# Two arms with the same program, chosen on each engine by the parity of the core's number

### What is the reference?

```python
def reference(...):
    for layer in range(DEPTH):
        if layer % 2 == 0:
            fq, fk, fv, fz, logf_p, sq, sk, sv, sz = ab_project(rmsnorm(hp, norm0_g), w_in0, b_forget)
            fo = fox_prompt(fq, fk, fv, logf_p)
            so = sb_prompt(sq, sk, sv)
            mix = jnp.concatenate([fo * jax.nn.silu(fz), so * jax.nn.silu(sz)], axis=-1)
            hp = hp + jnp.einsum('bsn,nd->bsd', mix, w_out0)
...
        else:
            u, v, z = c_project(rmsnorm(hp, norm1_g), w_in1, sgu_ln_g, sgu_ln_b)
            mixed = spatial_mix(v.reshape(Bp, S_ // C_CHUNK, C_CHUNK, C_WIDTH), w_sp, b_sp).reshape(Bp, S_, C_WIDTH)
            hp = hp + jnp.einsum('bsn,nd->bsd', u * mixed * jax.nn.silu(z), w_out1)
...
    y_prompt = rmsnorm(hp, final_g)
```

### What was edited?

The body of each engine's block becomes a named function. Each engine then reads the number of the core it runs on, takes it modulo two, and runs that function in the `If` arm or in the `Else` arm. The arms hold the same instructions, so each engine's stream is in memory twice, and an execution goes through one of the two.

```diff
-        @block.tensor
-        def _(pe):
+        def pe_program(pe):
             for g in range(-1, 8):
                 pe_window(pe, g)
             join(pe, 1)
...
-        @block.sync
-        def _(sp):
+        def sp_program(sp):
             for g in range(-1, 8):
                 sp_window(sp, g)
...
             sp.wait_ge(s_vo, 128)
             sp.wait_ge(s_yo, 144)
+
+        def by_role(eng, program):
+            with eng.If(eng.partition_id() % 2 == 0):
+                program(eng)
+            with eng.Else():
+                program(eng)
+
+        @block.tensor
+        def _(pe):
+            by_role(pe, pe_program)
...
+        @block.sync
+        def _(sp):
+            by_role(sp, sp_program)
```

More of the change, by code:

```diff
@@ L2253, in _, with act_program @@
             pe_out1(pe)
-        @block.scalar
-        def _(act):
+        def act_program(act):
             act_constants(act)
@@ L2263, in _, with dve_program @@
             act_out1(act)
-        @block.vector
-        def _(dve):
+        def dve_program(dve):
             for g in range(-1, 8):
@@ L2272, in _, with pool_program @@
             dve_out1(dve)
-        @block.gpsimd
-        def _(pool):
+        def pool_program(pool):
             load_first_slabs(pool)
@@ L2296, in _ @@
             sp.wait_ge(s_yo, 144)
+        def by_role(eng, program):
[6 more added lines that the diff above has]
+            by_role(pe, pe_program)
+        @block.scalar
+        def _(act):
+            by_role(act, act_program)
+        @block.vector
+        def _(dve):
+            by_role(dve, dve_program)
+        @block.gpsimd
+        def _(pool):
+            by_role(pool, pool_program)
+        @block.sync
+        def _(sp):
+            by_role(sp, sp_program)
     return nc
```

### Where does the old version spend its time?

How to read it: one execution, slowest core, us unless ns; L and a number is a source line. 1 busy time by engine, 2 the same in 40 slices (tenths; PEclk the granted TensorE clock), 3 DMA queues, 4 the chain that set the end, 5 groups by cost and what they waited for, 6 DMA issues and landing times.

```text
span 2229.0 us, 51299 instructions; the slowest of 8 cores (2218.5 to 2229.0 us)
## 1 busy us (share of the span) xinstructions
PE 2140.0 (96%) x18056; PEld 1505.2 (68%) x18056; DVE 692.4 (31%) x1475; ACT 788.8 (35%) x2269; POOL 458.3 (21%) x659
## 2 busy tenths in 40 slices
PE   4799999999999999999899999999999999999998
PEld 4666767667677777777644888876666666655564
DVE  4752323232113444444544210043321221211114
ACT  3426556565655434343521455540000000001111
POOL 1013333333332111110010011153223332210000
PEclk9899999999999999999999999999999999999999
DMA  9843534444344655547974444445445544436354
GB/s 230 224 78 53 97 74 90 78 68 88 68 87 86 119 92 106 105 78 137 195 183 139 105 70 70 77 62 96 86 76 93 92 72 77 76 62 148 87 121 161
DMA packets 107391, 228.82 MB, mean 103 GB/s; under 512 B 16784, under 2 KB 42000, under 8 KB 101392
## 3 DMA queue, kind: packets, MB, share of 16 engines
q0 software_dynamic: 63936, 142.63, 39.8%
q1 hardware_dynamic: 40176, 80.53, 11.4%
q10 hardware_dynamic: 3040, 2.39, 0.4%
HBM read 331.35 MB, written 36.77 MB: 165 GB/s over the span
## 4 chain that ended last, share of the span: by engine, by line
PE 91%; DMA 3%; ACT 2%; issue 2%; DVE 2%; POOL 0%; ACTq 0%; DVEq 0%; POOLq 0%; SPq 0%
PE bank L1946 21%; PE bank L825 16%; PE bank L812 13%; PE bank L1882 10%; PE bank L2186 10%; PE bank L1661 4%; PE bank L1117 1%; PE bank L1248 1%; PE bank L1202 1%; PE bank L1399 1%; DMA arena<-w_in 1%; PE bank L1319 1%; DMA o_sv<-arena 1%; PE bank L838 1%; PE bank L1066 1%
## 5 line engine op out<-in xcount | busy, mean ns | idle before, releaser
L1946 PE MATMUL bank<-arena 128*128 128x368 bf16 (+1 forms) x3072 | 477.6, 317 | 0.0
L825 PE MATMUL bank<-arena 128*128 128x256 bf16 (+1 forms) x3584 | 422.7, 275 | 18.1 <-DMA arena<-w_in 5.5
L1946 PEld LDWEIGHTS bank<-arena 128*128 128x128 bf16 x3072 | 297.9, 98 | 169.3
L825 PEld LDWEIGHTS bank<-arena 128*128 128x128 bf16 x3584 | 349.4, 99 | 75.3 <-issue 21.9
L812 PE MATMUL bank<-arena 128*128 128x368 bf16 (+3 forms) x1792 | 307.4, 326 | 1.9 <-DVE arena L922 1.9
L812 PEld LDWEIGHTS bank<-arena 128*128 128x128 bf16 x1792 | 163.4, 98 | 120.4 <-issue 4.6
L1882 PE MATMUL bank<-arena 128*128 128x256 bf16 x2048 | 226.1, 273 | 0.0
L2186 PE MATMUL bank<-arena 128*128 128x448 bf16 (+2 forms) x1280 | 222.5, 337 | 0.0
L1882 PEld LDWEIGHTS bank<-arena 128*128 128x128 bf16 x2048 | 199.4, 98 | 24.6 <-issue 0.4
L503 POOL DMA_DIRECT2D arena<-w_in x192 | 105.0, 562 | 500.9 <-PE bank L1879 246.0
L1992 ACT ACTIVATE arena<-bank 128x368 bf16<-128x368 f32 (+1 forms) x96 | 38.5, 473 | 439.9 <-PE bank L1946 439.9
(11 more groups left out here) (202 smaller groups left out, 2244.8 us busy)
## 6 DMA issues: line engine op xcount, KB each, us to landing
arena<-w_in POOLq DMA_DIRECT2D x320, 256.0 KB, 8.2
arena<-xall SPq DMA_DIRECT2D x24, 1024.0 KB, 11.0
arena<-w_out POOLq DMA_DIRECT2D x12, 896.0 KB, 16.4
arena<-csk POOLq DMA_DIRECT2D x16, 512.0 KB, 5.6
arena<-csv POOLq DMA_DIRECT2D x16, 512.0 KB, 6.9
arena<-cfk POOLq DMA_DIRECT2D x16, 512.0 KB, 7.6
arena<-cfv POOLq DMA_DIRECT2D x16, 512.0 KB, 9.7
arena<-w_out POOLq DMA_DIRECT2D x8, 1024.0 KB, 17.0
```

The source lines that it names most:

```text
L825: ins = pe.matmul(out=bk[0:rows, 0:264 if n == 1 else 256], lhsT=hT[:, c, t0:t0 + rows], rhs=w[:, c, :], start=(c == 0), stop=(c == 15))
L1946: ins = pe.matmul(out=o, lhsT=slab[:, k, wc], rhs=h1T[:, k, t0:t1], start=(k == 0), stop=(k == 15))
```

### How long did it take before?

| what | value |
|---|---|
| time, median of 3 runs | 2232.63 us (2230.19 to 2233.93) |
| span of the profiled execution (slowest core) | 2229.0 us |
| spans of the 8 cores | 2218.5 to 2229.0 us |
| instructions in the trace | 51299 |
| TensorE matmul busy | 2140.0 us (96%) |
| TensorE weight load busy | 1505.2 us (68%) |
| VectorE busy | 692.4 us (31%) |
| ScalarE busy | 788.8 us (35%) |
| GpSimd busy | 458.3 us (21%) |
| share of the chain that ended last on TensorE | 91% |

### Faster or slower?

The kernel needs nearly the same time, 0.19% more.

After the change the kernel takes 2236.49 us (median of 20 runs, 2232.96 us for the kernel before beside it). The ratio is 1.0019, with a 95% interval of 1.0012 to 1.0026: slower by 0.12% to 0.26%. The profiled execution took 2237.58 us, and its slowest core spans 2236.0 us.

What follows compares the result with a forecast made beforehand. The prediction took TensorE, busy for 96% of the span, to bound the kernel. Read, remainder and test, refetch and end jump summed to 2.5 to 6 us, taken as 4.5 us, giving 2237.0 us, range 2232 to 2247 us.

Steps and rivals of the forecast that it cites:

- The change acts only at the start and the end, all waits between stay, and an arm that isn't run costs nothing: Each engine's stream: work is added only at its ends, nothing inside an arm moves, and the unread second arm costs nothing.
- The delay is common to all engines, paid once and in full: Kernel start: the chain soon reaches a 15.83 us weight transfer, so a delay shared by all engines adds its whole length.
- The read 1 to 2 us, the remainder and the test under 0.5 us: Start of each engine's stream: reading the core's number from memory costs 1 to 2 us, remainder and test under 0.5 us.
- The refetch behind a jump 1 to 2 us: Start, on cores taking the second arm: fetching instructions anew behind the jump costs 1 to 2 us.
- The jump at the end 0.5 to 1.5 us: End of the first arm: the jump over the second arm lies on the path and costs 0.5 to 1.5 us.
- The odd cores are the slow ones already, so nothing is hidden: Core ends: odd cores at least 2224.9 us, even at most 2222.6 us; if odd ones jump, their delay shows fully.
- The sum, 4.5 us: Whole kernel: read, test, refetch and end jump together add 2.5 to 6 us, of which 4.5 us was taken.

### Why the forecast held, and which steps of it did not

The main cause of the rise from 2232.96 to 2236.49 us is the read of the core's number and the test, about 1.8 us that are put ahead of the first transfers on every core. With these alone, a near branch and one copy of the program, the kernel took 2235.69 us (ratio 1.002, 1.001 to 1.003), the same within the intervals as the change (1.0019, 1.0012 to 1.0026). The intervals (2 to 7 us and 3 to 6 us more than before) leave room for a share of the far jump.

The cores go in pairs (0 and 1, 2 and 3, and so on), and before the change one of each pair, now the odd and now the even one, ends at 2228.6 us and the other at 2222.7 us (medians). The change makes the odd core the late one in 99% of the cases, with ends at 2231.4 and 2222.4 us. The far jump, which starts the odd cores 10 us late on GpSimd, adds nothing to the time that can be measured as long as only one core of a pair jumps. When all cores jumped the kernel took 2243.24 us (ratio 1.0042). The later end of a pair moves with the start of the core that starts first. It moved by 2.3 us with the near branch (first loads 1.7 to 2.1 us late), by 2.8 us after the change (1.6 to 1.9 us), by 3.6 us with the arms swapped, so that the even cores jump (1.5 to 1.6 us), by 4.0 us when the branch held only waits, one for the even cores and a hundred for the odd ones (2.2 to 4.9 us on the even ones), and by 8.4 us when all jumped (4.3 to 8.7 us on all). That is a comparison of runs and doesn't show by itself how it comes about.

How the late start is paid back is seen in the transfers at the start. The chain of core 4, even, before the change and after it:

```profile
1.06 6.24 DMA arena<-xall
7.38 9.99 DMA arena<-xall
...
17.81 13.70 DMA arena<-xall
```

```profile
2.65 5.30 DMA arena<-xall
8.03 8.58 DMA arena<-xall
16.68 12.56 DMA arena<-xall
```

Its first transfer starts 1.6 us later, and the third 1.1 us earlier: each transfer takes 0.9 to 1.4 us less, in a stretch in which the partner issues its first input rows only at 5.36 us and its first weights at 10.74 us. The odd core gets its part later: on core 7 the two long waits of the chain for weights took 15.45 and 13.99 us before and 14.36 and 13.25 us after. VectorE's work on core 7 ran 8.5 us behind that of before at 30 us, 5.7 us at 50 us and 3.3 us at 90 us. Core 4's was 4.2 us ahead at 90 us. These are single executions, before against after. The start is bound by transfers: the 16 DMA engines of core 4 were busy all the time from 20 to 40 us before the change (columns: window, us, then engines' busy time and instructions, granted clock, DMA share, GB/s):

```profile
20.00:40.00 20.00, 11.37 (x80) 8.89 (x81) 11.93 (x13) 7.97 (x15) 1.50 (x1) 0.83 1.02 304
```

This is what one would see if the cores of a pair shared something that these transfers need; no run here measured what it is. The Trainium skill, page "HBM Reference", section "Specifications (TRN2)", says that the two cores of a pair share the bandwidth of one stack, and that one streaming alone gets more than its half. The runs here agree as far as they go: the pairs 0 and 1, 2 and 3, 4 and 5, 6 and 7 stand out, and each gains when the other is late.

Point by point:

- *The change acts only at the start and the end, all waits between stay, and an arm that isn't run costs nothing.* Right for the work and the arm: engines' busy times are as before (TensorE 2142.1 us against 2140.0 us), and the instruction queues moved 0.1 MB more, not 3.3 MB. Wrong for the waits: core 4's transfers of input rows took 5.30, 8.58 and 12.56 us instead of 6.24, 9.99 and 13.70 us.
- *The delay is common to all engines, paid once and in full.* Wrong. It was 1.6 to 1.9 us on the cores that fall through and 4.3 to 10.7 us on those that jump, by engine. If both cores of a pair jump, GpSimd starts 6.0 to 8.7 us late and both ends move by 8 us: little or nothing is paid back. If only one jumps, it starts 8.7 to 10.7 us late and the later end of the pair moves from 2228.6 to 2231.4 us, 2.8 us.
- *The read 1 to 2 us, the remainder and the test under 0.5 us.* Right: 0.83 + 0.46 us, and some 0.2 us until the branch.
- *The refetch behind a jump 1 to 2 us.* This is the term that was mis-sized. On core 7 it was 3.8 us to SyncE's first instruction and 9.06 us to GpSimd's. The estimate was made from the transfer of one instruction packet (1.1 us), but on core 7 no transfer is issued before 6.36 us although the first five packets had started by 3.78 us, and there is a second round of packets from 7.50 us on. The Trainium skill, page "Runtime: NRT & Kernel Launch", section "Instruction fetch mechanics", says that fetching ahead is only sequential and that a taken branch beyond the two pages at hand waits for a fetch. The traces agree: a taken jump over a few instructions let GpSimd start at 3.28 us, a far one at 11.58 us.
- *The jump at the end 0.5 to 1.5 us.* It was 2.5 us, and only on the cores of the first arm, which end early anyway (2222.4 us against 2231.2 us), so it isn't in the time.
- *The odd cores are the slow ones already, so nothing is hidden.* Wrong. That was read from one execution (odd cores 2224.9 us at least, even ones 2222.6 us at most). Over 23 executions the odd cores span 2225.9 us and the even ones 2227.3 us; in each pair one core is some 6 us late, and it is the odd one half of the time. The change settles that it is always the odd one. Much was hidden: a core that would have been late by chance is late by the jump instead.
- *The sum, 4.5 us.* By the medians it was 3.5 us, by the interval of the ratio 2.7 to 5.8 us. It came near in part by luck: two errors worked against each other, a jump two and a half to six times dearer than the 1.5 us in the middle of its range, and a payback that was not in the sum; and the jump at the end, which was in the sum, is not in the time. Only the read and the test have both their size and their place right.

After the change the distance within a pair grows again late in the profiled execution: VectorE's work on core 7 is behind that of core 6 by 11.0 us at 400 us (by core 6's time), 12.8 us at 480 us, 13.4 us at 1060 us and 15.2 us at 1090 us. Both steps of 1.8 us fall where core 7's granted clock was lower. The first one, core 7 and then core 6 (columns as above):

```profile
480.00:500.00 20.00, 19.30 (x158) 11.50 (x155) 5.01 (x11) 10.54 (x32) 7.91 (x15) 0.92 0.45 70
```

```profile
480.00:500.00 20.00, 19.32 (x178) 15.04 (x178) 7.45 (x16) 9.98 (x31) 7.93 (x15) 1.00 0.90 183
```

A granted clock of 0.92 instead of 1.00 over 20 us is 1.6 us of work, about that step. TensorE had waited 1.48 us for ScalarE at 477.85 us, just before. At the second step the granted clock is 0.74 on core 7 (1080 to 1100 us) and 0.83 on core 6 at the same work (1065 to 1085 us). So of core 7's 9.7 us over the kernel before, where it was 3.3 us behind at 90 us, a part is the clock's and not the start's.

What stays open: why the clock fell at 480 us on core 7 and not on core 6, and whether it does so more often on a core that starts late. Over the executions after the change the later core of a pair has nearly the same mean granted clock as the earlier one (0.9913 against 0.9915). In the kernel before it is 0.9901 against 0.9911, and by an estimate 0.0010 of 2230 us is 2 of the 5.9 us between them; whether the clock makes a core late or follows from it, no run shows. Why the near branch puts 3 us on the time for 1.8 us at the start isn't told apart from the spread of single executions either.

### What carries over to other kernels?

When cores run the same program, judge them by the median of many executions and in pairs; a difference between two cores in one execution can turn round in the next, as it did here between the cores of a pair. A branch by core ahead of the first transfers cost its read, 1.8 us with the test, on every core here and, on those that jumped far, 3 to 4 us to SyncE's first instruction and 8 to 10 us to GpSimd's; price it by an instruction's start behind a jump, not by the transfer of one packet. Moving the first transfers ahead of such a read didn't help by itself, as the read was slow beside them: with them moved, GpSimd's first load of its register took 5.73 us instead of 0.83 us, and the kernel took 2236.82 us (ratio 1.0025, 1.0001 to 1.0048).

### What did the runs show of the hardware that was not expected?

- Behind the far jump instruction packets come in two rounds, on core 7 some 4 us apart: five packets from 3.45 us, five from 7.50 us. ScalarE issued one transfer at 6.38 us and its next at 11.68 us.
- In the kernel before, with the same program and the same start, one core of a pair ends at 2222.7 us and the other at 2228.6 us, and which is which changes by the execution. In the profiled execution the two of a pair were within 1.0 us of each other at 30 us and 2.0 to 5.7 us apart at 90 us (VectorE's work), so much of the distance arises while weights and input still stream in.
- A small lead may be enough to tip it; one run with 44 pairs is all there is on it. With the near branch, odd cores issued their first rows at 2.80 to 2.81 us and even ones at 2.94 to 3.09 us, and the odd core ended first in 68% of the cases, against 51% before.
- A register load from memory took 0.83 us on GpSimd before the core had any transfers under way, and 5.73 us beside the first transfers.
